# The causal mask of an attention block as a minimum on VectorE behind the exponential, in place of four products on TensorE ahead of it

## The diff under test

The four products that add -30000 to the masked scores in PSUM are gone. VectorE instead takes, in place, the minimum of `PT` and a constant `limit` (0 where masked, the largest bf16 number elsewhere) over the two 128x128 blocks of two heads of a diagonal group. The new stage stands in the plan behind the attention step that follows the diagonal group's own; the value products of that group wait for it.

```diff
+    limit = np.where(s_idx <= t_idx, 3.3895313892515355e38, 0.0).astype(np.float32).astype(ml_dtypes.bfloat16)
...
         plan.append(("att", s, 0))
+        if 1 <= s <= gr.n and gr.is_last(s - 1):
+            pp, hp, jj = gr.of[s - 1]
+            plan.append(("mask", 4 * pp + hp, 0))
         if s >= 2 and gr.is_last(s - 2):
...
-                                     rhs=QT[p % 2][hh * 64:(hh + 1) * 64, hp, lo:256], start=(x == 0), stop=(x == 1 and not diag), skip_group_check=True)
-                if diag:
-                    for x in range(2):
-                        for hh in range(2):
-                            m = e.matmul(pS[k % 2][:, hh, x * 256:x * 256 + 128], lhsT=ident[:, :], rhs=maskneg[:, :], start=False,
-                                         stop=(x == 1), skip_group_check=True)
+                                     rhs=QT[p % 2][hh * 64:(hh + 1) * 64, hp, lo:256], start=(x == 0), stop=(x == 1), skip_group_check=True)
                 m.then_inc(s_full, 1)
...
-                e.wait_ge(pt_full, k + 1)
+                if diag:
+                    e.wait_ge(mask_done, n + 1)
+                else:
+                    e.wait_ge(pt_full, k + 1)
                 e.wait_ge(vs_full, k + 1)
...
+                elif stage == "mask":
+                    p, hp = g // 4, g % 4
+                    k = gr.number(p, hp, p % NP)
+                    e.wait_ge(pt_full, k + 1)
+                    blocks = bcast_ap(PT[:, k % N_PT, 0, 0:1], [[N_PT * 1024, 128], [512, 2], [256, 2], [1, 128]])
+                    e.tensor_tensor(out=blocks, in0=blocks, in1=bcast_ap(limit[:, 0:1], [[128, 128], [0, 2], [0, 2], [1, 128]]),
+                                    op=ALU.min).then_inc(mask_done, 1)
```

More of the change, by code:

```diff
@@ L42, in make_consts @@
     t_idx = np.arange(128)[None, :]
-    maskneg = np.where(s_idx <= t_idx, 0.0, -30000.0).astype(np.float32).astype(ml_dtypes.bfloat16)
+    limit = np.where(s_idx <= t_idx, 3.3895313892515355e38, 0.0).astype(np.float32).astype(ml_dtypes.bfloat16)
     triu = (s_idx <= t_idx).astype(np.float32)
@@ L60, in make_consts @@
     cossin = np.concatenate([np.cos(ang), np.sin(ang)], axis=1).astype(np.float32)
-    return dict(ident=ident, maskneg=maskneg, triu=triu, dT=dT.reshape(128, RET_HEADS * 128), rdec=rdec, cossin=cossin)
+    return dict(ident=ident, limit=limit, triu=triu, dT=dT.reshape(128, RET_HEADS * 128), rdec=rdec, cossin=cossin)
 class Groups:
@@ L211, in build_nc @@
     ident_d = nc.dram_tensor("ident", [128, 128], BF16, kind="ExternalInput").ap()
-    mask_d = nc.dram_tensor("maskneg", [128, 128], BF16, kind="ExternalInput").ap()
+    limit_d = nc.dram_tensor("limit", [128, 128], BF16, kind="ExternalInput").ap()
     triu_d = nc.dram_tensor("triu", [128, 128], F32, kind="ExternalInput").ap()
@@ L271, in build_nc @@
         ident = sb("ident_s", [128, 128], BF16)
-        maskneg = sb("mask_s", [128, 128], BF16)
+        limit = sb("limit_s", [128, 128], BF16)
         triu = sb("triu_s", [128, 128], F32)
@@ L305, in build_nc @@
         pv_done = sem("pv_done")
+        mask_done = sem("mask_done")
         o_taken = sem("o_taken")
@@ L341, in sp_program @@
             e.dma_start(out=ident[:, :], in_=ident_d[:, :]).then_inc(const_in, 16)
-            e.dma_start(out=maskneg[:, :], in_=mask_d[:, :]).then_inc(const_in, 16)
+            e.dma_start(out=limit[:, :], in_=limit_d[:, :]).then_inc(const_in, 16)
             e.dma_start(out=triu[:, :], in_=triu_d[:, :]).then_inc(const_in, 16)
```

## The program it belongs to

```python
log_f = jax.nn.log_sigmoid(f_logit.astype(jnp.float32))
c = jnp.cumsum(log_f, axis=1).transpose(0, 2, 1)
...
logits = jnp.einsum('bhqd,bhkd->bhqk', qb, kb) * scale
logits = logits + c[:, :, q0:q1, None] - c[:, :, None, :q1]
...
logits = jnp.where(kpos <= qpos, logits, -jnp.inf)
p = jax.nn.softmax(logits, axis=-1)
outs.append(jnp.einsum('bhqk,bhkd->bhqd', p.astype(vb.dtype), vb))
```

## Baseline

| | |
|---|---|
| time, median of 3 runs | 2234.42 us (2226.27 to 2234.44) |
| profiled execution, its own time | 2225.78 us |
| its span, slowest core | 2224.2 us |
| spans of the 8 cores | 2216.4 to 2224.2 us |
| TensorE busy | 2080.2 us (94%) |
| GpSimd busy | 1349.4 us (61%) |
| ScalarE busy | 1437.0 us (65%) |
| VectorE busy | 1138.5 us (51%) |
| chain that ended last, TensorE's share | 83% |
| mean granted clock of the 8 cores | 0.987 to 0.991 |

### One profiled run, no edit

One profiled execution on the slowest core, in us unless ns is written; L12 is line 12 of the kernel. 1 busy time (PEld: TensorE's weight loads), 2 busy tenths in 40 slices (PEclk: granted clock), 3 DMA queues, 4 the chain that ended last, 5 costly groups with the idle time before them and its releaser, 6 DMA issues.

```text
span 2224.2 us, 65374 instructions; the slowest of 8 cores (2216.4 to 2224.2 us)
## 1 busy us (share of the span) xinstructions
PE 2080.2 (94%) x22656; PEld 1252.6 (56%) x22656; DVE 1138.5 (51%) x2818; ACT 1437.0 (65%) x1888; POOL 1349.4 (61%) x2158
## 2 busy tenths in 40 slices
PE   1789999999999999999999999999999999999986
PEld 0455555666665656556565555566666565656643
DVE  0477666555554445344347766655555444533412
ACT  0133455666677777888873345566667777788784
POOL 4344565666666667667664456666666666766653
PEclk9899999999999999999999999999999999999998
DMA  9912111111110111011011211111111011100101
GB/s 119 140 42 79 61 61 61 58 45 52 61 61 30 46 48 61 30 33 61 30 40 62 79 61 61 61 61 42 53 60 61 30 53 41 61 30 23 40 1 67
DMA packets 44088, 120.48 MB, mean 54 GB/s; under 512 B 5504, under 2 KB 13824, under 8 KB 43776
## 3 DMA queue, kind: packets, MB, share of 16 engines
q1 hardware_dynamic: 38016, 105.81, 14.4%
q0 software_dynamic: 5760, 10.50, 4.2%
HBM read 93.24 MB, written 33.55 MB: 57 GB/s over the span
## 4 chain that ended last, share of the span: by engine, by line
PE 83%; issue 5%; DMA 4%; DVE 3%; ACT 3%; POOL 2%; DVEq 0%; SPq 0%; ACTq 0%; POOLq 0%
PE pj L391 28%; PE pS L407 14%; PE pO L431 12%; PE pj L514 11%; PE pj L460 10%; PE pj L381 3%; DMA W<-w_in 2%; PE pS L412 2%; ACT PT L567 2%; DMA xin<-x 1%; DVE gret L668 1%; PE pj L485 1%; POOL VS L808 1%; PE pj L479 1%; PE pj L448 1%
## 5 line engine op out<-in xcount | busy, mean ns | idle before, releaser
L567 ACT ACTIVATE PT<-pS 128x1024 bf16<-128x1024 f32 (+1 forms) x1088 | 1069.1, 997 | 456.4 <-PE pS L407 348.6
L808 POOL TENSOR_TENSOR VS<-VA,w 128x260 bf16<-128x260 bf16 x1088 | 711.6, 675 | 249.4 <-ACT w L539 152.2
L391 PE MATMUL pj<-W,uT 128*128 128x512 bf16 x3072 | 767.2, 383 | 18.4 <-DMA W<-w_in 10.4
L431 PEld LDWEIGHTS pO<-VS,PT 128*128 128x128 bf16 x8448 | 393.5, 98 | 221.2 <-issue 94.3
L431 PE MATMUL pO<-VS,PT 128*128 128x65 bf16 x8448 | 445.1, 194 | 32.1 <-ACT PT L567 12.7
L391 PEld LDWEIGHTS pj<-W,uT 128*128 128x128 bf16 x3072 | 263.7, 98 | 340.7 <-issue 112.2
L407 PE MATMUL pS<-QT,KT 64*128 64x256 bf16 (+1 forms) x4352 | 421.3, 272 | 0.0
L460 PE MATMUL pj<-uT,W 128*128 128x256 bf16 x2048 | 257.5, 275 | 7.7 <-DVE gret L668 7.1
L514 PE MATMUL pj<-WO,mixT 128*128 128x512 bf16 x1024 | 257.9, 385 | 5.0 <-DVE mixT L716 5.0
L460 PEld LDWEIGHTS pj<-uT,W 128*128 128x128 bf16 x2048 | 189.4, 98 | 50.9 <-issue 30.8
L746 POOL TENSOR_TENSOR qk<-t_cos,t_sin 128x256 bf16<-128x256 f32 x128 | 93.4, 730 | 163.5 <-DVE t_sin L596 163.1
(11 more groups left out here) (77 smaller groups left out, 2007.4 us busy)
## 6 DMA issues: line engine op xcount, KB each, us to landing
xin<-x SPq DMA_DIRECT2D x64, 512.0 KB, 3.6
xres<-x SPq DMA_DIRECT2D x64, 512.0 KB, 4.1
y<-o_sb SPq DMA_DIRECT2D x64, 512.0 KB, 3.0
W<-w_in POOLq DMA_DIRECT2D x24, 256.0 KB, 28.5
cst<-cossin SPq DMA_DIRECT2D x64, 64.0 KB, 4.0
W<-w_in POOLq DMA_DIRECT2D x8, 258.0 KB, 19.2
WO<-w_out POOLq DMA_DIRECT2D x8, 256.0 KB, 49.4
g2t<-g SPq DMA_DIRECT2D x1, 512.0 KB, 11.0
```

The costliest lines, as they stand in the source:

```text
L391: m = e.matmul(pj[b][:, :], lhsT=uT[(g // 2) % 2][:, kc, (g % 2) * 128:(g % 2 + 1) * 128], rhs=W[:, kc, COL[stage]:COL[stage] + 512], star ...
L431: m = e.matmul(pO[:, o:o + 65], lhsT=PT[:, k % N_PT, hh, c0:c0 + 128], rhs=VS[:, k % N_VS, x, hh, :], start=(jj == 0 and x == 0 and r == 0 ...
L567: e.activation(out=PT[:, g % N_PT, :, 0:n], in_=pS[g % 2][:, :, 0:n], func=AF.Exp, scale=0.125).then_inc(pt_full, 1)
L808: e.tensor_tensor(out=VS[:, g % N_VS, :, :, :], in0=VA[:, 2 * jj:2 * jj + 2, 2 * hp:2 * hp + 2, :], in1=bcast_ap(w[:, 2 * jj, 2 * hp:2 * h ...
```

## Measured

Slower: a run takes 2.4% more time than it did.

The changed kernel is slower. Its two undisturbed executions took 2284.42 and 2284.78 us; the ratio to the kernel before is 1.0235, 95% interval 1.0204 to 1.0265, some 52 us on a time near 2230 (two more executions, 2318.03 and 2452.15 us, had cores of a die at a lower clock and are left out).

What follows compares the result with a forecast made beforehand. The prediction took TensorE to bound the kernel (busy 2080.2 of 2224.2 us). From near 2231 us, 28 us saved less some 12 us back nets about 16 us off: 2215 us, range 2198 to 2240.

Steps and rivals of the forecast that it cites:

- Four products a group are worth 0.22 us, 28 us in all: TensorE, 128 diagonal groups: dropping the mask products saves 0.22 us a group, of 0.33 charged; 28 us in all.
- The operation takes about 0.4 us, at most 0.69, and VectorE has room for it: VectorE: 128 added operations, estimated 0.4 us each, upper bound 0.69, with room for 50 to 90 us more.
- The value products wait 0.1 us a group on average, some 12 us back: TensorE's value products in diagonal groups: a guessed average wait of 0.1 us for the mask, some 12 us back.
- The sparse pairs: Pairs with microseconds of projections between two steps: the mask was claimed to hold TensorE for nothing there.
- My one way to the other side: Most diagonal groups lose 0.45 us at VectorE's queue: 30 us more, near 2264 us; slower by over 0.5%: 0.13.

## Afterwards

### Why the prediction was wrong

I forecast 2215 us, 0.7% faster, and the change made the kernel 2.35% slower (ratio 1.0235, interval 1.0204 to 1.0265).

The main cause is a wait on VectorE. The new minimum waits there for the exponential, VectorE takes its work in order, and what stands behind the minimum is held for as long as the minimum waits (4.69 us at one diagonal group of the fourth pair of heads), until TensorE needs its result. A kernel in which the same operation ran on VectorE at the same place, on a tile of its own and waiting for nothing, took 2210.5 to 2214.7 us, 0.7% less than before. With the wait for the exponential put back on VectorE, and no engine waiting for the minimum's result, it took 2277.6 to 2287.0 us: 3.1 points, some 69 us, for one wait. Some 38 us of them are new idle time of TensorE ahead of its value products (73.0 us against 35.2); the granted clock took a good part of the rest, as estimated below.

- *Four products a group are worth 0.22 us, 28 us in all: right.* With no mask at all the kernel took 2200.3 to 2203.1 us, some 27 us less than before; step by step the products gave 25.5 us. The chain charges the products 0.33 us a group, but 0.11 us of that is the step from half-row to full-row products, which the next product pays when they are gone.
- *The operation takes about 0.4 us, at most 0.69, and VectorE has room for it: right.* Its median was 0.425 us, its mean 0.526. Alone, without its waits, it cost some 12 us.
- *The value products wait 0.1 us a group on average, some 12 us back: this is the step that failed first.* They lost 36.4 us, 0.28 us a group. I read 0.4 to 0.7 us off a dense step, found 0.43 us there afterwards, and then thinned it out by VectorE's mean busy share. But the order of the plan is the same in every pair of tiles: in the dense pairs (the second half of each sequence, 64 of the 128 diagonal groups) the value products lost 32.3 us of the 36.4, 0.50 us a group. For the first and third pair of heads, where VectorE empties a bank straight ahead of the minimum in nearly every pair of tiles, it was 0.72 us a group; for the other two, where VectorE mostly stands idle until the exponential comes, 0.29. The sparse pairs lost 0.06 us a group, next to nothing, as I said.
- *No term for what stands behind the minimum: the larger error, as it hid a second loss of the same size.* My one way to the other side priced every group at 0.45 us of waiting for the minimum, and had banks emptied later "on top", without a time (its 30 us on the 2231 us that I started from would also be 2261, not 2264). What came late was the division that frees the output bank for the next pair of heads. The value products after that lost 34.6 us, 28.7 of them behind the fourth pair of heads, where the four operations of the retention's gated norm were done well ahead before and now stand between the minimum and the division. With the minimum moved behind these four for that pair of heads, and nothing else changed, the second loss fell to 4.5 us and the kernel took 2258.2 to 2265.1 us, against 2284.4 and 2284.8.
- *A rival of my own, that the second loss only follows from value products that come late, is out.* With value products that never wait for the minimum, the second loss grew to 52.8 us.

The two losses are not to be added as if each could be cured alone. Both end at VectorE's queue; where the second ends last, freeing the first gives nothing there. That the kernel with the first wait gone took as long as the changed one is partly a coincidence: its first loss fell by 37.8 us, its second grew by 18.2, and the clock took a part. Between 200 and 2100 us no core of the kernel before shows a stretch at half clock (1.2 of 2.4 GHz); the changed kernel's cores show 2 to 5 of them, 7 to 20 us a core, and those of the kernel that waited for the exponential alone 11 to 17, 41 to 75 us. What that costs can be read from the same steps on cores that ran them at full clock: in the changed kernel the steps with such a stretch took 2.5 to 7.7 us a core longer than on its median core, 0.35 to 0.49 us for each us at half clock. In the other kernel most cores have the stretches at the same steps; there the core with 41.0 us at half clock took 2134.1 us from the first scores to the last and the one with 75.1 us took 2147.4, 0.39 us for each. By these rates the half clock costs that kernel some 15 to 30 us, an estimate. The stretches go with long single waits of TensorE more than with its idle time as a whole: the kernel that waited for the exponential alone had less idle time ahead of its value products than the changed one (73.0 us against 87.0), but, between 200 and 2100 us, 17 waits of over 1.7 us a core where the changed kernel had none over 1.6, and on its slowest core 13 of the 15 stretches began at the end of such a wait or within 2 us after it. No run took the waits away and left the stretches, or the other way round.

### What to carry to other kernels

Moving work from a full engine to a half-empty one is priced by where it stands in that engine's order: list what is ahead of the new operation (it delays the consumer) and what is behind it (it is held for as long as the operation waits for its input). A plan that repeats makes the same collision every time, so read one step of each kind and multiply, and don't average by the busy share. Put an operation that waits on another engine behind the work that is ready early, and look where that work is late: in the first pair of tiles of each sequence the same move cost 6 us.

### What the runs showed that was not expected

The four operations of the gated norm, unchanged, took 2.66 us behind the minimum and 1.13 us ahead of it. In the first case GpSimd started four operations on `VS` at the same time, and the two engines took turns: VectorE's ended at 765.01, 765.64, 766.27 and 766.89 us, each 0.14 us behind the end of one of GpSimd's (764.87, 765.49, 766.12 and 766.75). The four would have been done by 765.4 us at their old pace. The Trainium skill, SBUF — State Buffer, section Who interferes with whom, says that a VectorE instruction with two SBUF inputs contends with a GpSimd instruction that reads SBUF; these have two SBUF inputs, and the trace agrees, with about 0.70 us an operation beside GpSimd against 0.35 us alone. The four together are 1.53 us longer, which is all that TensorE stood for at the next value products (1.53 us): at the old pace the division would have ended by about 766.1 us, an estimate, in time for them. So the second loss there may need both, the norm behind the wait and GpSimd beside it. No run took GpSimd's operations away, so how much of the second loss this makes up stays open.

The second thing is how exactly the loss repeats. The eight cores of the kernel before took between 2089.2 and 2093.4 us from the first scores to the last, and against that kernel the changed one's third pair of heads lost 0.68 us in the step behind its diagonal group in 14 of the 16 dense pairs of tiles.
